# Mixer heads: the 32 sample states pass through three places in SBUF instead of five

## What was changed

The number of places goes from five to three. All states pass through `cs`; `halves` holds none. State n goes to place n % 3, and after the store of n GpSimd loads n + 2 instead of n + 4. The two loads ahead of the head loop, with the wait before them, are gone, and so is ScalarE's wait for the stores out of `halves`. Every count of landings that is waited for follows from `SLOTS`, through the same formulas.

```diff
-SLOTS = 5
+SLOTS = 3
...
     def state(n):
 
         k = n % SLOTS
-        return cs[:, k] if k < 3 else halves[:, (k - 3) * HC * DH:(k - 2) * HC * DH].rearrange(
-            "p (c e) -> p c e", e=DH)
+        return cs[:, k]
...
         banks[0] = 4
 
-        for k in range(3, SLOTS):
-            act.wait_ge(sem(f"state_out_{k}"), 16 * ((NSM * HA - k + SLOTS - 1) // SLOTS))
         high_at(U_PQ[0])
         high_at(U_PQ[0] + 1)
         norm(0)
...
         pool.dma_start(io["bias_rows"], rt[0:HB, :].rearrange("p (o w) -> p o w", o=1).to_broadcast(
             [HB, P, BIASW])).then_inc(sem("bias_stored"), 16)
-        pool.wait_ge(halves_used, 2 * (U_QKV - U_IN))
-        for n in range(3, SLOTS):
-            pool.dma_start(state(n), io["state_in"][n]).then_inc(sem(f"state_in_{n}"), 16)
         for h in range(HA):
             for b in range(NSM):
                 n = NSM * h + b
```

## What the kernel has to compute

```python
m_new = jnp.maximum(F_L + m, g.max(-1))
decay = jnp.exp(F_L + m - m_new)
wk = ws * kb
C_new = decay[..., None, None] * C + jnp.einsum('bshd,bshe->bhde', wk, vb)
num = jnp.einsum('bhts,bshe->bthe', s, vb) + w_inter * jnp.einsum('bthd,bhde->bthe', qb, C)
h = num / jnp.maximum(jnp.abs(den), ...)[..., None]
# both groups: h = sigmoid(o_pre) * h; return h @ w_out; C_new is an output
```

## The kernel as it stood

| | |
|---|---|
| median of three runs | 2359.7 us |
| the profiled execution's own time | 2358.1 us |
| its span | 2356.3 us |
| mean granted TensorE clock | 0.975 |
| PE busy | 2255.5 us (96%) |
| ScalarE busy | 1136.2 us (48%) |
| VectorE busy | 1487.4 us (63%) |
| GpSimd busy | 947.5 us (40%) |
| HBM read, written | 391.90 MB, 44.63 MB |
| issues of state loads, stores | 32, 32, of 1024 KB each |

### Profiler output for the unedited kernel

One profiled execution on the slowest core, in us unless ns is written; L12 is line 12 of the kernel. 1 busy time (PEld: TensorE's weight loads), 2 busy tenths in 40 slices (PEclk: granted clock), 3 DMA queues, 4 the chain that ended last, 5 costly groups with the idle time before them and its releaser, 6 DMA issues.

```text
span 2356.3 us, 45223 instructions
## 1 busy us (share of the span) xinstructions
PE 2255.5 (96%) x14420; PEld 1963.8 (83%) x14420; DVE 1487.4 (63%) x3175; ACT 1136.2 (48%) x2241; POOL 947.5 (40%) x786
## 2 busy tenths in 40 slices
PE   7989999899999999999999888899999999999997
PEld 6955456799999999788787677899999998887876
DVE  5215454419938999666765734199379996667656
ACT  6523333246664444455555532556644444555554
POOL 5711111168987666001100240779876671011000
PEclk9999999999999999999999989999999999999999
DMA  4588877545554444457665532445544444575652
GB/s 164 167 233 327 350 306 283 186 144 164 185 186 144 142 142 140 148 194 265 215 217 176 180 130 79 163 144 186 179 159 139 140 141 155 183 261 192 243 176 101
DMA packets 110091, 437.69 MB, mean 186 GB/s; under 512 B 12605, under 2 KB 13205, under 8 KB 100537
## 3 DMA queue, kind: packets, MB, share of 16 engines
q1 hardware_dynamic: 92712, 335.26, 42.6%
q0 software_dynamic: 17008, 100.25, 11.8%
q10 hardware_dynamic: 288, 1.08, 0.1%
HBM read 391.90 MB, written 44.63 MB: 185 GB/s over the span
## 4 chain that ended last, share of the span: by engine, by line
PE 89%; DVE 4%; ACT 2%; issue 2%; POOL 1%; DMA 1%; ACTq 0%; POOLq 0%; DVEq 0%; SPq 0%
PE pa L434 75%; PE pb L434 14%; POOL split L1813 1%; DMA raw<-in_units 1%; DVE big L1638 1%; ACT big L991 0%; DVE halves L1638 0%; ACT split L963 0%; ACT big L1185 0%; DVE big L1754 0%; DMA big<-in_x 0%; DVE top L1318 0%; DVE big L1744 0%; DVE big L1740 0%; ACT big L1167 0%
## 5 line engine op out<-in xcount | busy, mean ns | idle before, releaser
L963 ACT CAST split<-raw 128x512 fp32r<-128x512 f32 x1176 | 722.8, 621 | 896.9 <-PE pa L434 830.9
L434 PE MATMUL pa<-xh,split 128*128 128x256 f32 (+1 forms) x5280 | 973.0, 285 | 33.7 <-DVE xl L1330 24.0
L1813 POOL TENSOR_TENSOR split<-raw,split 128x512 fp32r<-128x512 f32 x664 | 864.8, 1313 | 282.6 <-ACT split L963 240.5
L434 PEld LDWEIGHTS pa<-xh,split 128*128 128x128 f32 x5280 | 825.2, 190 | 38.6 <-issue 22.3
L434 PE MATMUL pa<-xl,split 128*128 128x256 f32 (+1 forms) x2640 | 745.9, 283 | 0.0
L434 PE MATMUL pa<-split,wsplit 128*128 128x512 f32 x3072 | 708.9, 392 | 6.4 <-DVE wsplit L1512 6.4
L434 PEld LDWEIGHTS pa<-split,wsplit 128*128 128x128 f32 x3072 | 578.8, 189 | 134.8 <-issue 14.6
L1337 DVE TENSOR_TENSOR split<-raw,split 128x512 fp32r<-128x512 f32 x512 | 353.7, 692 | 267.5 <-ACT split L963 266.1
L434 PEld LDWEIGHTS pa<-xl,split 128*128 128x128 f32 x2640 | 502.9, 190 | 0.0
L1459 DVE TENSOR_SCALAR scb<-pa,top 128x128 f32<-128x128 f32 x512 | 168.3, 396 | 0.0
L1474 DVE TENSOR_TENSOR big<-big,top 128x256 f32 (+1 forms) x128 | 139.0, 1086 | 42.1 <-ACT top L1022 29.1
(11 more groups left out here) (283 smaller groups left out, 1566.9 us busy)
## 6 DMA issues: line engine op xcount, KB each, us to landing
raw<-in_units SPq DMA_DIRECT2D x636, 512.0 KB, 3.3
big<-in_state_in POOLq DMA_DIRECT2D x20, 1024.0 KB, 9.1
out_state_out<-big POOLq DMA_DIRECT2D x20, 1024.0 KB, 7.4
halves<-in_state_in POOLq DMA_DIRECT2D x12, 1024.0 KB, 9.7
out_state_out<-halves POOLq DMA_DIRECT2D x12, 1024.0 KB, 6.8
out_c_prompt<-big POOLq DMA_DIRECT2D x4, 1024.0 KB, 5.1
bias_rows<-scb POOLq DMA_DIRECT2D x1, 3072.0 KB, 39.6
big<-in_skeys POOLq DMA_DIRECT2D x2, 1024.0 KB, 7.4
```

Of the source, the lines that this page charges most:

```text
L434: return pe.matmul(out, lhs, rhs, start=start, stop=stop)
L963: nc.scalar.copy(split[:, 2 * (n % 2) + half, 0, :], ring[:, slot, half * 512:(half + 1) * 512]).then_inc(high_done, 1)
L1813: nc.gpsimd.tensor_tensor(split[:, v, 1, :], ring[:, (a + k) % RING, o], split_f[:, v, 0, :], ALU.subtract).then_inc(low_done["pool"], 1)
```

## A guess before measuring

The prediction took PE, busy 96% of the span, to bound the kernel. It added 21.3 us for heads 0 to 2 and 3.5 for the last head, 24.8 on 2358.1, giving 2383 us, range 2364 to 2400.

## Measured

Change in run time: +1.0%.

The changed kernel took 2383.9 us (median of 5 runs, 2377.5 to 2384.9) against 2357.4 for the kernel before in the same comparison: ratio 1.0105, interval 1.0087 to 1.0123. It is slower by 1%, as forecast (2383, range 2364 to 2400), and not by 2%. (One run of the kernel before, 3766.18 us, is disturbed; it is in the median 2357.4 and not in the ratio, which is therefore not the quotient of the two medians.) The profiled execution took 2384.9, its span 2383.1, which is 26.8 more than before.

The account below looks back on a forecast made before the run.

Parts of the forecast that it names:

- The mechanism: Head stages: each load comes two samples nearer its use; ScalarE waits for landings, PE idles about 7 us more a head.
- b2: Head 1 sample whose load was to land at 245.0 and stay hidden, with 1.0 us to spare before the prompt-state copy.
- The sum: Whole kernel: 21.3 us for heads 0 to 2 plus 3.5 for the last head, 24.8 us in all.
- rival 3: The clock rival: lowered PE clock before each head's last projection adds up to 3.4 us per head, 2393; chance 0.10.
- The recurrence of head 1: Head 1: load, decay and store times worked out sample by sample, until PE reads the last sample 7.1 us later.
- S: Mixer: time from issue to landing of a state store, taken as 8.3 us in the new burst.
- S + L - 10.3: Heads 0 to 2: general form of the delay per head, 7.1 us with the values taken.
- L: Mixer: time from issue to landing of a state load, taken as 9.1 us in the new burst.
- 7.1 us in each of three heads: Heads 0 to 2: PE reads each head's last sample 7.1 us later and the delay is kept, 21.3 us.
- The last head: Last head: PE reads the final sample 2.5 to 4.5 us late, taken as 3.5.
- Hidden anyway: Head stages: loads land in about 4.1 us, so the delay is 0 and the time 2358; chance 0.15.
- Slower by over 2%: Head stages: late stores also hold the next store; 13.6 us per head, 51 in all, time 2409; chance 0.05.

Follow-up runs that it names:

- e3: The kernel before with its five places, but loading the state two samples ahead behind each store instead of four: 2378.5 us, ratio 1.0089.
- e2: The kernel before with four places instead of five, order of issue as before: 2357.0 us, ratio 1.0004.
- e4: The changed kernel with two places instead of three, and two first loads: 2544.5 us, ratio 1.0801 to the kernel before.
- e12: The changed kernel with 20 unused matmuls added in PE's waiting time: 2380.9 us, ratio 1.0110 to the kernel before.
- e1: The changed kernel with GpSimd issuing each load ahead of the store instead of behind it: 2431.2 us, ratio 1.0313 to the kernel before.
- e10: The changed kernel with loads behind the first three on ScalarE's queue, stores alone on GpSimd's: 2383.1 us, ratio 1.0122 to the kernel before.
- e9: The changed kernel with only 4 KB of each state stored: 2372.0 us, ratio 1.0075 to the kernel before.

## Review

### Why the prediction was right, and where it was not

**The mechanism: right.** Nothing outside the head stages changed; b2 and b3 stayed hidden, b4 to b7 became late in heads 0 to 2 (in the last head b6 and b7), ScalarE waited for landings, PE for the updates. Three runs carry it: e3 has the loss with five places, e2 has none of it with a lead of three samples, e4 has the cycle alone. Two of its signs came out otherwise. PE's waits for an update grew by 17.5 us (30.7 for 13.2), 4.4 a head and not about 7. And ScalarE did wait for b2, 10.3 us, in the time in which it had waited for PE before the copy.

**The sum: near in part by luck.** Of the 25.7 us of the four stages, 18.2 are PE's idle time, which is what the terms of the sum (24.8) stand for; 7.5 are slower matmuls, which the sum put at nothing and rival 3 had priced. In e12, with part of the clock given back, the loss was nearly the same, so the two shares trade against each other to an extent that no run separates.

**The recurrence of head 1: right to 1 us.** Head 1 now begins 9.92 us later (247.31 for 237.39). Less that, the stores of b4 to b7 go out at 267.2, 274.5, 281.7 and 289.0; worked out were 267.5, 275.3, 282.2 and 290.0.

**S: mis-sized, and in the wrong place.** The step "POOL must first see b4's store landed: 267.5 + 8.3" fails. The store, issued at 277.09, landed after 7.0 us, at 284.1, before POOL asked; the load of b7 goes out behind the store of b5, at 284.98. So the general form S + L - 10.3 is wrong for landings of this size. What decides is the cycle over two samples, ready(n+2) = ready(n) + 0.53 + L + 5.1: with L = 8.8 at b7 it gives 14.4, and 14.5 are measured (284.44 to 298.93). That the number came out all the same is luck: 8.3 from b4's store ends half a microsecond after b5's store goes out, just when the load would have left anyway. e3 shows this from the other side, e4 with the cycle one sample long.

**L: 9.1 taken, 8.9, 8.9 and 8.8 measured** for b5 to b7 of head 1, 8.1 over the stage.

**7.1 us in each of three heads: 8.8, 6.4 and 4.7.** The sum is 19.9 for 21.3. The spread goes with PE's clock: without the busy time they are 5.1, 3.7 and 5.8. In head 1 the data of b7 was ready at 298.9 and PE came at 300.88, since the projection after b6 took 7.53 us at a mean granted clock of 0.68 (5.39 before the change, at 1.00); 8.0 late, of which the stage kept 6.4, as 16 matmuls of the next prompt part took 2.88 us where they had taken 4.56. So "7.1 is kept" holds only as a mean.

**The last head: 5.8 for 3.5.** b6's load was late too (decay 1.12 us held), and L for the last was 8.5: 3.9 by the prediction's own form. The traces split the 5.8: the read of b7 starts 3.7 us later, counted from that of b2 (PE waited 1.15 us for b6 and 2.53 for b7); 0.6 lie before, where 16 matmuls of the prompt part took 9.24 us for 8.59; 1.4 lie behind it, where the output tile after b7 took 5.39 for 3.83.

**b2: as forecast, with little to spare.** In head 2 its load landed late enough for the first copy of the prompt's state to hold PE for 0.7 us, once.

**The rivals.** Hidden anyway: the least of the loads took 7.0, and with 4 KB stores 5.0; the 4.1 of a lone store was never theirs. The clock: present (mean granted 0.971 for 0.975), with 7.5 us of busy time in the head stages where the rival had 10, and a cost to the kernel that stays open (e12). Its price per head does not follow from the stretch that it names: 4.00 us at 0.50 cost 2.0, not 3.4; 3.4 comes out of the whole lowered stretch, 241 to 250 us, granted 0.66, 0.50 and 0.70 in its three parts of 3 us. The last projection of head 1 lost 2.1. Slower by over 2%: needed S + L of 23, there were 13.7 in the median. It is not far off in the code, though: e1, which moves one block of lines, has its mechanism (the next store held behind the wait for a store to land) and cost 75 us. A gain: none. The Trainium skill, "DMA: Bandwidth & Descriptors", section "Anatomy of one DMA", gives the estimate of 4.4 us for a lone transfer; that is near the 4.1 of the lone store, and every load of a state here took longer, 4.9 us at the least (e10).

**Still open.** Whether any order hides three places: e10, the cleanest tried, needs S + L under 10.3 and had 15.5. How much of e9's remainder is the prompt's store, how much the units and how much the clock was not separated. And what the lowered clock costs the changed kernel.

### What to carry to other kernels

Count the buffers of a ring (the places that the states take in turn) in samples of lead, not in bytes: write down the cycle from issue to issue (issue, landing behind whatever stands ahead in the queue, the work until the data is ready) and divide by the samples that it spans; where the quotient is under the time that the bound engine takes for a sample (5.2 us here), a further buffer is worth nothing (five and four places); where it is over (7.3 with three places, 12.7 with two), the difference is lost at each sample of an unbroken run, here b4 to b7 of a head with three places. A transfer's time is that of its pair: take L from a row in which the same things stand ahead of it. And whoever moves a load ahead of a store must follow the store too.

### What was not expected of the hardware

- A load of 1 MB with only 4 KB ahead of it landed in 5.0 us at the least, a store of 1 MB by itself in 4.1. Behind a store of 1 MB issued 0.53 us earlier the load took 7.0 to 7.1 in quiet stretches.
- Splitting loads and stores over two queues left the sum of the landings as it was or raised it: 8.0 + 7.5 against 6.1 + 8.7 in the same stretch, and 5.6 + 8.1 over the whole run.
- 19.1 us of added matmuls in PE's gaps made the others of the stage 9.4 us faster, and the kernel's time changed by nothing that can be measured (2380.9 for 2383.9, intervals of the ratio overlap).
